# Token-major output projection and layer norm for the last layer of a two-block transformer step

**Profile.** One profiled execution on the slowest core, in us unless ns is written; L12 is line 12 of the kernel. 1 busy time (PEld: TensorE's weight loads), 2 busy tenths in 40 slices (PEclk: granted clock), 3 DMA queues, 4 the chain that ended last, 5 costly groups with the idle time before them and its releaser, 6 DMA issues.

```text
span 2989.5 us, 45296 instructions
## 1 busy us (share of the span) xinstructions
PE 2913.0 (97%) x16516; PEld 2528.2 (85%) x16516; DVE 2152.9 (72%) x2420; ACT 1417.4 (47%) x1691; POOL 428.3 (14%) x400
## 2 busy tenths in 40 slices
PE   8999999999999999999999999999999997999997
PEld 7888888888888888888888888888888886888786
DVE  6666757876677677766666667776888686888777
ACT  6656644346654444443443344544434545434543
POOL 1000000203010000000000000116921100980110
PEclk9999999999999999999999999999999999999998
DMA  6454565654356556665565665565564454555453
GB/s 199 153 159 150 169 190 183 209 174 132 123 169 199 187 188 206 192 191 186 170 195 181 190 193 185 181 191 177 168 190 147 157 189 128 178 169 180 134 162 113
DMA packets 517168, 518.39 MB, mean 173 GB/s; under 512 B 17688, under 2 KB 514443, under 8 KB 517032
## 3 DMA queue, kind: packets, MB, share of 16 engines
q1 hardware_dynamic: 512416, 509.68, 54.3%
q0 software_dynamic: 4080, 6.30, 0.8%
q10 hardware_dynamic: 536, 0.59, 0.1%
HBM read 514.39 MB, written 2.12 MB: 173 GB/s over the span
## 4 chain that ended last, share of the span: by engine, by line
PE 57%; DVE 10%; ACT 3%; issue 2%; DVEq 0%; POOL 0%; ACTq 0%; POOLq 0%
PE PG L1794 37%; PE PG L1797 18%; DVE WL L1090 3%; ACT WH L602 1%; DVE G L1103 1%; DVE MIX L1560 1%; DVE G L1330 0%; DVE XRES L1659 0%; DVE TT L1671 0%; DVE F L1103 0%; DVE TT L1272 0%; DVE MIX L1447 0%; PE PX L1843 0%; ACT YH L699 0%; ACT L760 0%
## 5 line engine op out<-in xcount | busy, mean ns | idle before, releaser
L1794 PE MATMUL PG<-XH,WH 128*128 128x512 f32 x4864 | 1550.4, 400 | 28.7 <-DVE WL L1090 14.5
L1090 DVE TENSOR_TENSOR WL<-RAW,WH 128x1024 fp32r<-128x1024 f32 (+1 forms) x948 | 1133.3, 1232 | 404.1 <-ACT WH L602 393.8
L602 ACT ACTIVATE WH<-RAW 128x1024 fp32r<-128x1024 f32 (+1 forms) x972 | 989.7, 1050 | 706.4 <-PE PG L1797 480.1
L1797 PEld LDWEIGHTS PG<-XH,WL 128*128 128x128 f32 x4864 | 918.0, 189 | 217.5
L1797 PE MATMUL PG<-XH,WL 128*128 128x256 f32 x4864 | 959.4, 279 | 0.0
L1794 PE MATMUL PG<-YH,WH 128*128 128x512 f32 x2848 | 899.8, 397 | 7.4 <-DVE YH L1118 3.7
L1794 PEld LDWEIGHTS PG<-XH,WH 128*128 128x128 f32 x4864 | 747.7, 190 | 45.5 <-issue 31.0
L1797 PEld LDWEIGHTS PG<-YH,WL 128*128 128x128 f32 x2848 | 535.7, 188 | 126.7
L1797 PE MATMUL PG<-YH,WL 128*128 128x256 f32 x2848 | 560.2, 278 | 0.0
L1794 PEld LDWEIGHTS PG<-YH,WH 128*128 128x128 f32 x2848 | 434.9, 189 | 12.0 <-issue 10.4
L1103 DVE TENSOR_REDUCE G<-PG 128x512 f32<-128x1024 f32 x198 | 241.3, 1219 | 35.8 <-PE PG L1797 35.8
(11 more groups left out here) (283 smaller groups left out, 1541.0 us busy)
## 6 DMA issues: line engine op xcount, KB each, us to landing
RAW<-in_w_in_dram SPq DMA_DIRECT2D x488, 512.0 KB, 4.8
RAW<-in_w_ffn_gu_dram SPq DMA_DIRECT2D x176, 512.0 KB, 4.6
RAW<-in_w_ffn_down_dram SPq DMA_DIRECT2D x88, 512.0 KB, 4.6
RAW<-in_w_out_dram SPq DMA_DIRECT2D x64, 512.0 KB, 4.7
RAW<-in_w_rnn_out_dram SPq DMA_DIRECT2D x40, 512.0 KB, 4.6
RAW<-in_w_attn_out_dram SPq DMA_DIRECT2D x32, 512.0 KB, 4.7
RAW<-in_w_o_dram SPq DMA_DIRECT2D x32, 512.0 KB, 4.6
RAW<-in_w_ple_gate_dram SPq DMA_DIRECT2D x32, 512.0 KB, 4.7
```

Of the source, the lines that this page charges most:

```text
L602: nc.scalar.activation(WH[:, u % SLOTS, 0:nk, :], RAW[:, u % SLOTS, 0:nk, :], ACT.Copy)\
L1090: V_.tensor_tensor(WL[:, u % SLOTS, 0:nk, :], RAW[:, u % SLOTS, 0:nk, :], WH[:, u % SLOTS, 0:nk, :].bitcast(fp), ALU.subtract).then_inc(s. ...
L1794: mm(PG[:, 2 * par + j, :], WH[:, slot, kk, P * j:P * j + P], x, start=grp.opens and n == 0 and kk == 0, stop=False)
L1797: last = mm(PG[:, 2 * par + j, T:2 * T], WL[:, slot, kk, P * j:P * j + P], x[:, 0:T], start=False, stop=grp.closes and n == len(units) - 1 ...
```

**Starting point.**

- median of 3 runs: 2988.45 us (2988.3 to 2990.27)
- profiled execution, own time: 2991.23 us
- span of the profiled execution: 2989.5 us
- TensorE (PE) busy: 2913.0 us (97%)
- VectorE (DVE) busy: 2152.9 us (72%)
- ScalarE (ACT) busy: 1417.4 us (47%)
- granted clock, mean: 0.991 of full
- HBM read: 514.39 MB, mean 173 GB/s

**Computes.**

```python
ALPHA = (2 * DEPTH_2) ** 0.25          # DEPTH_2 = 2, EPS_2 = 1e-5

def layer_norm(x, g, b):
    x32 = x.astype(jnp.float32)
    mu = jnp.mean(x32, axis=-1, keepdims=True)
    var = jnp.mean(jnp.square(x32 - mu), axis=-1, keepdims=True)
    y = (x32 - mu) * lax.rsqrt(var + EPS_2) * g.astype(jnp.float32) + b.astype(jnp.float32)
    return y.astype(x.dtype)

def hybrid_layer(x, ...):              # ya: differential, yb: dilated attention, yc: convolution
    ...
    y = jnp.concatenate([ya, yb, yc], axis=-1) @ w_out     # 256 x 2048 by 2048 x 2048
    return layer_norm(ALPHA * x + y, ln_g, ln_b)

def reference(...):
    x = first_block(...)
    for layer in range(2):
        x = hybrid_layer(x, ...)       # the second call gives the kernel's output
    return x                           # 256 tokens x 2048, float32
```

**Patch.** In layer 1 (the last), the output projection has the activations stationary and the weights moving: a result has 128 tokens on the partitions and up to 512 output columns, and high and low parts add up in one PSUM range. A wide unit is 2 chunks by 512 columns, again 512 KB. The columns go in groups of 512, 512, 512, 256 and 256. The residual XRES is transposed by TensorE while the projection runs, and ScalarE copies it back. The layer norm takes its mean and variance with bn_stats and bn_aggr per token. The last 256 columns are multiplied for tokens 0 to 127 over all chunks, then for tokens 128 to 255. Gain and bias are loaded as rows broadcast to all partitions, in a tile that shares the place of XH (ROWS). Layer 0 is unchanged.

```diff
+        self.wide, self.uk, self.cols = wide, UK // 2 if wide else UK, 2 * COLS if wide else COLS
...
-        return [(k, min(UK, self.K - k)) for k in range(0, self.K, UK)][self.part]
+        return [(k, min(self.uk, self.K - k)) for k in range(0, self.K, self.uk)][self.part]
+    def fills(self):
+        return [n * self.cols // COLS for k, n in self.units()]
...
+            if l in TOKEN_MAJOR:
+                V2 = 2 * U
+                out = [Group(wo, DC, 0, 0, YH, part=slice(2, V2), closes=False, wide=True),
+                       Group(wo, DC, 2 * COLS, 0, YH, part=slice(2, V2), closes=False, ahead=1, wide=True),
+                       Group(wo, DC, 0, 0, YH, part=slice(0, 2), opens=False, seen=2 * V2 - 2, wide=True),
+                       Group(wo, DC, 2 * COLS, 0, YH, part=slice(0, 2), opens=False, wide=True)]
+                phases.append(Phase(f"outa{l}", 1, out, {0: [0, 0, 0, 0, 3], 2: [1]}))
+                phases.append(Phase(f"outb{l}", 1, [Group(wo, DC, 4 * COLS, 0, YH, wide=True),
+                                                    Group(wo, DC, 6 * COLS, 0, YH), Group(wo, DC, 7 * COLS, 0, YH)]))
+                continue
...
-            for g in range(DC // 2):
-                sp.wait_ge(s.tpd, TPD_OUT + g + 1)
-                sp.dma_start(A["out"][0].rearrange("(b p) d -> p b d", p=P)[:, :, COLS * g:COLS * g + COLS],
-                             OUTV[:, :, COLS * g:COLS * g + COLS]).then_inc(s.out, 16)
-            sp.wait_ge(s.out, 16 * (DC // 2))
+            for n in range(4 * NB):
+                b, g = divmod(n, 4)
+                sp.wait_ge(s.final, n + 1)
+                sp.dma_start(A["out"][0, P * b:P * b + P, 512 * g:512 * g + 512],
+                             OUTV[:, b, 512 * g:512 * g + 512]).then_inc(s.out, 16)
+            sp.wait_ge(s.out, 16 * 4 * NB)
...
+            def keep_x(q):
+                for n in (q, q + 1):
+                    act.wait_ge(s.turned_x, c.next("turned_x"))
+                    nc.scalar.activation(pair(XRES, n), two(PX[:, n % 2, :]), ACT.Copy).then_inc(s.kept_x, 1)
+                    act.wait_ge(s.kept_x, c.next("kept_x"))
+            def load_rows(l):
+                act.dma_start(LN_G, A["ln_g_2"][l].partition_broadcast(P)).then_inc(s.rows_in, 16)
+                act.dma_start(LN_B, A["ln_b_2"][l].partition_broadcast(P)).then_inc(s.rows_in, 16)
+            def post_outa(i, j, l):
                 if j == 0:
                     diff_squares()
                 elif j == 1:
                     diff_rms()
                     diff_high(1)
+                if l in TOKEN_MAJOR and j:
+                    keep_x(2 * j - 2)
                 if j >= 2:
                     evacuated()
+            def post_outb_rows(i, j):
+                if j == 0:
+                    keep_x(6)
+                if j < 2:
+                    evacuated()
+                if j == 1:
+                    nc.scalar.preload_act_table_set("natural_log_exp_and_others")
+                if j == 2:
+                    for b in range(NB):
+                        act.wait_ge(s.moments, c.next("moments"))
+                        r = IRR[:, b:b + 1]
+                        done(nc.scalar.activation(r, MOM[:, b, 1:2], ACT.Ln, bias=EPS2))
+                        nc.scalar.activation(r, r, ACT.Exp, scale=-0.5).then_inc(s.act, 1)
+                        act.wait_ge(s.act, c.next("act"))
...
+            def rows_sum(grp, b, g):
+                par = c.n.get("group", 0) % 2
+                at = grp.col
+                x = XRES[:, at // P:(at + grp.cols) // P, P * b:P * b + P]
+                y = OUTV[:, b, at:at + grp.cols]
+                return V_.scalar_tensor_tensor(y.rearrange("p (c n) -> p c n", n=P), x, ALPHA,
+                                               PG[:, 2 * par + b, 0:grp.cols].rearrange("p (c n) -> p c n", n=P),
+                                               ALU.mult, ALU.add)
+            def rows_read(grp, ins):
+                ins.then_inc(s.evac, 1)
+                c.add("group")
+                dve.wait_ge(s.evac, c.value("group"))
+            def rows_stats(grp, b, g):
+                return V_.bn_stats(STATS[:, b, g, :], OUTV[:, b, grp.col:grp.col + grp.cols])
+            def rows_done(grp, g):
+                dve.wait_ge(s.unit, c.next("seen", grp.seen))
+                dve.wait_ge(s.kept_x, c.next("kept_x", grp.cols // COLS))
+                for b in range(NB):
+                    ins = rows_sum(grp, b, g)
+                rows_read(grp, ins)
+                for b in range(NB):
+                    ins = rows_stats(grp, b, g)
+                done(ins)
+            def rows_moments(b, g):
+                V_.bn_aggr(MOM[:, b, :], STATS[:, b, 0:g + 1, :]).then_inc(s.moments, 1)
+                dve.wait_ge(s.moments, c.next("moments"))
+            def rows_inverse(b):
+                ms, r, t = IRM[:, b:b + 1], IRR[:, b:b + 1], IRT[:, b:b + 1]
+                done(V_.tensor_scalar(ms, MOM[:, b, 1:2], EPS2, None, ALU.add))
+                from_act()
+                done(V_.scalar_tensor_tensor(t, ms, -0.5, r, ALU.mult, ALU.mult))
+                done(V_.tensor_tensor(t, t, r, ALU.mult))
+                done(V_.scalar_tensor_tensor(r, t, 1.5, r, ALU.add, ALU.mult))
+            def rows_out(b, n):
+                cols = slice(512 * n, 512 * n + 512)
+                y = OUTV[:, b, cols]
+                done(V_.scalar_tensor_tensor(y, y, MOM[:, b, 0:1], LN_G[:, cols], ALU.subtract, ALU.mult))
+                V_.scalar_tensor_tensor(y, y, IRR[:, b:b + 1], LN_B[:, cols], ALU.mult, ALU.add).then_inc(s.final, 1)
+                dve.wait_ge(s.final, c.next("final"))
+            def post_outb_rows(grp, j):
+                g = j + 2
+                if j < 2:
+                    rows_done(grp, g)
+                    return
+                dve.wait_ge(s.kept_x, c.next("kept_x"))
+                dve.wait_ge(s.half, 1)
+                done(rows_sum(grp, 0, g))
+                done(rows_stats(grp, 0, g))
+                rows_moments(0, g)
+                rows_inverse(0)
+                dve.wait_ge(s.rows_in, 32)
+                for n in range(3):
+                    rows_out(0, n)
+                dve.wait_ge(s.unit, c.next("seen", grp.seen))
+                rows_read(grp, rows_sum(grp, 1, g))
+                done(rows_stats(grp, 1, g))
+                rows_moments(1, g)
+                rows_out(0, 3)
+                rows_inverse(1)
+                for n in range(4):
+                    rows_out(1, n)
             def post_outa(grp, j, l):
                 if j == 0:
                     diff_gated()
                 elif j == 1:
                     from_act()
                     diff_out(1, l)
-                if j >= 2:
+                if j >= 2 and l in TOKEN_MAJOR:
+                    rows_done(grp, j - 2)
...
-            for q in range(DC // 2):
-                dve.wait_ge(s.tp, TP_OUT + q + 1)
-                V_.tensor_copy(OUTV[:, :, COLS * q:COLS * q + COLS], PG[:, q % 4, :].rearrange(
...
+            def rows_group(grp, fresh=(), mid=None, halves=False):
+                par = (c.n.get("group", 0) + grp.ahead) % 2
+                if grp.opens and c.n.get("group", 0) >= 2:
+                    pe.wait_ge(s.evac, c.value("group", grp.ahead - 1))
+                units = grp.units()
+                for half in range(NB if halves else 1):
+                    for n, (k0, nk) in enumerate(units):
+                        slot = (c.n.get("unit", 0) + (n if halves and half == 0 else 0)) % SLOTS
+                        if not halves or half == 0:
+                            pe.wait_ge(s.lo, c.value("unit", 1 + (n if halves else 0)))
+                        if n < len(fresh) and fresh[n]:
+                            pe.wait_ge(s.op, c.next("op", fresh[n]))
+                        wh, wl = (w[:, slot, :, :].rearrange("p (a b) c -> p a (b c)", a=grp.uk) for w in (WH, WL))
+                        for kk in range(nk):
+                            x = grp.X[:, grp.base + k0 + kk, :]
+                            opens = grp.opens and n == 0 and kk == 0
+                            closes = grp.closes and n == len(units) - 1 and kk == nk - 1
+                            for b in (half,) if halves else range(NB):
+                                to = PG[:, 2 * par + b, 0:grp.cols]
+                                mm(to, x[:, P * b:P * b + P], wh[:, kk, :], start=opens, stop=False)
+                                mm(to, x[:, T + P * b:T + P * b + P], wh[:, kk, :], start=False, stop=False)
+                                last = mm(to, x[:, P * b:P * b + P], wl[:, kk, :], start=False, stop=closes)
+                        if not halves or half == NB - 1:
+                            last.then_inc(s.unit, 1)
+                            c.add("unit")
+                        elif n == len(units) - 1:
+                            last.then_inc(s.half, 1)
+                        if mid and n in mid:
```

(113 more changed lines are left out.)

**Predicted.** TensorE was taken to bound the kernel until the last projection matmul, with a serial tail behind it. 17 + 1 - 3.5 - 3.5 = 11 us off 2988.45 gave 2977.5 us, range 2971 to 2984.

**After the run.** About level: a run takes 0.23% less time than it did.

The changed kernel takes 2982.36 us (median of 10 runs, 2981.11 to 2985.07), the kernel before 2989.94 us on the same occasion. The ratio is 0.9977, with a 95% interval of 0.9968 to 0.9986, so the change gives 7.6 us, a quarter of a per cent. Forecast were 11 us off and 2977.5 us, with a range up to 2984. The forecast started from 2988.45 us, the median of three runs, so of the 4.9 us between forecast and measured time 1.5 lie in that starting point and 3.4 in the gain.

A forecast was written before the change was run, and what follows sets the result against it.

The forecast's parts named there:

- The tail gives 17 us: Behind the last projection matmul: a serial tail of about 30 us shrinks to 13 us, a gain of 17 us.
- The transposes cost 3 to 4 us, less one feature sum of 1 us: In the last projection's matmul stream: 32 added transposes cost 3 to 4 us, one dropped feature sum saves 1 us.
- the wait for the last chunks: Second group of the last projection: the chain from the split exceeds the two units and transposes left by about 1.5 us.
- The hand-over of the last heads costs 3.5 us more: At the head sum behind the second unit: TensorE waits nearly 4 us for the sixth unit's split; 3.5 us more loss.
- The rival: Last projection: 2 MB of broadcast rows hold up weights, clock at half for 15 us or more, 2993 us; slower 0.02.
- the loss of 1.7 us: Kernel before, around its one wait of 1.85 us: the clock fell to 0.83 of full, 1.7 us lost.
- Nothing else was expected to move: Outside the tail, transposes, feature sum and hand-over: matmul columns are the same, and the sum has no further term.

**Why the prediction was right in its direction and mechanism, and its gain 3.4 us too large.**

The change made the kernel 7.6 us faster (ratio 0.9977, 0.9968 to 0.9986). Its cause is the tail behind the last projection matmul: 14.2 us instead of 30.3. The projection itself became 7.3 us longer and gave nearly half of that back, above all because TensorE stood for 3.9 us at the head sum of the last attention heads and ran at half clock behind it. The 1.2 us that are left between the two profiled executions came in before the projection. Forecast were 11 us of gain.

**The tail gives 17 us: nearly.** The forecast was a tail of 13 us: VectorE reaches the second half of the tokens 1 us late, ten passes take 0.7 us each, and small steps and the last store follow. Measured were a tail of 14.2 us and 16.1 us of gain. Each of the ten passes took 0.75 us and advanced VectorE by 0.79, 0.9 us more in all, and VectorE came 1.6 us late. Two runs show where the gain lies. With the last 256 columns multiplied for all tokens together the kernel took 2987.91 us, 5.6 more, and its tail was 5.7 us longer; that order alone is a third of the tail's gain, and without it the kernel is not told apart from the kernel before (ratio 0.9996, 0.9987 to 1.0005). The kernel before without its last transposes and copies took 4.8 us less than with them, and its tail was 5.2 us shorter. The rest, 5.2 us by subtraction, is put down to the norm's own form; no run isolates it.

**The transposes cost 3 to 4 us, less one feature sum of 1 us: right.** Four places of eight transposes take 0.87 us each on the chain, 3.5 us; with all of them left out the kernel took 2.1 us less. Eight of them stand in front of the wait for the last chunks and only fill it: that wait grew from 1.9 to 2.8 us without them. The one feature sum (column sums by TensorE inside the projection) that the change removes took 0.9 us. Of transposes the Trainium skill says ("TensorE: Matmul & The Clock Gate", "Part 4: PE-mode transpose") that one of bf16 took about 275 ns in a kernel's context. The trace agrees as to the single instruction, 272 ns here for fp32, but eight in a row advance the chain by 0.87 us, 0.11 us each, and that is what the sum needs.

**The hand-over of the last heads costs 3.5 us more: the right mechanism, mis-sized, and the main step that failed.** TensorE forms the head sum, with which the last four chunks are made, behind the second unit of the second group. The forecast was that ScalarE and VectorE must split that group's sixth unit first, so that TensorE stands at the head sum for nearly 4 us. The wait was 3.92 us. The run with the head sum two units later shows the cause: the wait is gone and the kernel takes 2974.55 us, 7.8 less. The rival, that 2 MB of broadcast rows of gain and bias hold up the weights, fell: loaded 40 us later they left the wait at 3.7 us and the time at 2982.94. What was missed is the clock behind the wait. The forecast added nothing for it beyond the loss of 1.7 us that one trace of the kernel before showed behind a wait of 1.85 us. Behind the new wait the clock stood at half (granted 0.50, which is 1.2 GHz) for the head sum and the nine matmuls after it, and 2.9 us were lost. The wait for the last chunks was 1.9 us (forecast 1.5). Together: 3.9 of new wait, 1.2 of clock (2.9 less 1.7) and 0.1 of old wait, 5.2 us where 3.5 were forecast.

**Nothing else was expected to move: no run contradicts it.** The part of the program ahead of the projection is unchanged, and in the profiled execution it ended 1.2 us later, at 2863.23 instead of 2862.06. Executions of kernels with the same code up to there ended it at 2861.92 (head sum two units later), 2860.64 (last 256 columns for all tokens together) and 2863.03 (without the residual's transposes). They lie up to 2.6 us apart, so the 1.2 us are not shown to be a cost of the change. The first layer's projection shows one source of such differences. The same wait for the same chunks stands there in both kernels, 1.9 and 1.8 us long. The rows give a stretch, busy times of TensorE, weight loads, VectorE, ScalarE and GpSimd, then the granted clock, the DMA share and GB/s. Kernel before:

```profile
2385.00:2395.00 10.00, 8.14 (x47) 6.96 (x46) 6.35 (x8) 4.18 (x6) 0.00 (x0) 1.00 0.30 99
```

and kernel after:

```profile
2385.00:2395.00 10.00, 8.15 (x39) 6.92 (x39) 5.25 (x6) 2.64 (x4) 0.00 (x0) 0.83 0.29 94
```

In one execution the clock fell behind the wait, in the other not; in the second layer it was the other way round, 0.83 before and 1.00 after. The kernel before without its last transposes and copies, whose code is the same up to there, kept the full clock behind the second layer's wait:

```profile
2880.00:2890.00 10.00, 8.15 (x46) 6.95 (x45) 6.31 (x8) 4.17 (x6) 0.00 (x0) 1.00 0.31 99
```

So the 1.7 us that the forecast booked against the kernel before were chance. The median over 10 runs evens this out, one profile doesn't.

The sum of what was measured: 16.1 + 0.9 (the feature sum) - 3.5 - 5.2 - 1.2 = 7.1 us, against 7.6 of the two spans. The other 0.5 us were not traced to a place.

**What to carry to other kernels.**

When a group of work gets more units while the ring keeps its slots, count anew at which unit an engine that works in program order can take up anything else. Here six units instead of three on a ring of four put the jobs of two engines behind a slot that TensorE had yet to free, and TensorE waited for those jobs; one line that asks for the sum two units later was worth as much as the whole change. In a serial tail, first split the last piece of work so that the tail's first half lies under its second: that was 5.6 us here for the last 256 columns, against 4.8 us for not turning the result back.

**What the runs showed of the hardware.**

- The clock behind a short wait of TensorE is not settled by the wait's length. In the kernel before it fell behind 1.85 us in the second layer (0.83 over 10 us) and stayed at 1.00 behind 1.9 us in the first; in the same code without the last transposes and copies it stayed at 1.00 behind the second layer's wait of 1.8 us. In the changed kernel it stayed at 1.00 behind 1.9 us, and with the last 256 columns for all tokens together, the code being the same up to there, it fell to 0.83 behind 2.0 us. Behind 3.9 us nine matmuls of 512 columns came 0.43 us apart instead of 0.23. The Trainium skill says ("TensorE: Matmul & The Clock Gate", "What's actually happening") that the monitor that sets the clock runs freely and does not start with the kernel, so that the point of a change varies from run to run. That a clock falls in one execution and not in another at the same place agrees with it; that this is the reason is not shown here.
- Matmuls with the weights moving and the activations stationary ran at nearly the same pace as the other way round: 0.228 us for 512 columns and 0.120 us for 256, against 0.232 and 0.115 us before, at full clock in both.
- Two loads of 1 MB each that broadcast one row of 8 KB to 128 partitions landed after 8.4 and 11.2 us beside the weight stream. ScalarE stood idle for 4.6 us before the fifth unit's split until a weight transfer that ran beside them had landed. With the two loads moved away TensorE's wait at the head sum was only 0.2 us shorter.
